# C's tiles as full float32 products in the head of a hybrid encoder layer

## The edit

C's tiles are no longer split. TensorE multiplies the raw float32 weights by the scaled x itself, 132 columns wide, as soon as each channel tile is scaled; a float32 product takes more passes than a float32r one. C's four tiles go in two pairs, (0, 1) and (2, 3), and ScalarE moves each result out, where VectorE copied and added two halves. No C weights pass through `hi` and `lo`.

The root is spread from 32 rows at a time: each of four products has 32 rows of ones and 32 rows of a narrower diagonal (96 or 160 columns). The mean is taken in ScalarE's root, not on VectorE. The last part of block 0's squares goes to TensorE by itself instead of being added to the running total first.

K's first piece is loaded before x's second block and K's second piece in its middle; the vector of rows is loaded later. Both K tiles run before block 1's sum over the partitions; block 1's root is spread after V's first channel tile. dt's products take both halves of the tokens for one channel tile before the next.

```diff
+ROWG = 32
-C_BANK = (0, 1, 6, 7)
+C_BANK = (6, 7, 0, 1)
...
-    spread = [at(f"spread{b}", [P, n, P], r5 + XAT[b] * P * 4) for b, n in enumerate(XPOS)]
+    spread = [at(f"spread{b}", [P, ROWG, n], r5 + XAT[b] * ROWG * 4) for b, n in enumerate(XPOS)]
...
-        return ps[:, 3, 0:3 * CHUNK] if b == 0 else ps[:, 4:6, 0:5 * CHUNK // 2]
+        return ps[:, 2:2 + P // ROWG, 0:XPOS[b] * ROWG]
...
+            sp.dma_start(side[:], side_d).then_inc(S("side_landed"), 16)
             sp.dma_start(cols[:], cols_d).then_inc(S("cols_landed"), 16)
-            sp.dma_start(rows[:], rows_d[0:1, :].to_broadcast((P, N_ROWS))).then_inc(S("rows_landed"), 16)
-            sp.dma_start(side[:], side_d).then_inc(S("side_landed"), 16)
-            for n in range(3):
+            for n in range(PIECE["k", 0] + 1):
                 piece(n)
             x_load(XQ)
             x_load(XQ + 1)
-            piece(3)
+            piece(PIECE["k", 1])
             x_load(XQ + 2)
             x_load(XQ + 3)
-            piece(4)
+            piece(PIECE["v", 0])
+            piece(PIECE["v", 1])
             sp.dma_start(wdt[:], wdt_d).then_inc(S("wdt_landed"), 16)
+            sp.dma_start(rows[:], rows_d[0:1, :].to_broadcast((P, N_ROWS))).then_inc(S("rows_landed"), 16)
...
+            def c_move(g):
+
+                act.wait_ge(S("piece_done"), PIECE["c", g] + 1)
+                sc.copy(craw[:, g, :], ps[:, C_BANK[g], 0:SEG]).then_inc(S("c_in"), 1)
+
             def root_x(b):
-                act.wait_ge(S("rms_mean"), b + 1)
-                sc.activation(of_block(b), of_block(b), ACT.Sqrt).then_inc(S("rms_root"), 1)
+                act.wait_ge(S("rms_summed"), b + 1)
+                act.wait_ge(S("eps_set"), 1)
+                sc.activation(of_block(b), ps[:, 2, 0:XPOS[b]], ACT.Sqrt, bias=stat[:, 15:16], scale=1.0 / D).then_inc(S("rms_root"), 1)
...
             root_x(0)
-            for n in range(3):
-                hi(n)
             for u in range(XQ):
                 h_high(u)
-            hi(3)
+            hi(PIECE["k", 0])
+            c_move(0)
+            c_move(1)
             square_x(XQ)
             square_x(XQ + 1)
-            hi(PIECE["c", 0] + LEAD)
-            hi(PIECE["c", 1] + LEAD)
+            c_move(2)
+            c_move(3)
+            hi(PIECE["k", 1])
             square_x(XQ + 2)
             square_x(XQ + 3)
+            k_move(0)
+            hi(PIECE["v", 0])
+            hi(PIECE["v", 1])
...
             def sum_squares(b, part):
 
-                total, new, n = sq[b][0], sq[b][part], b * (2 * XQ - 1) + 2 * part
+                total, new, last = sq[b][0], sq[b][part], b == 0 and part == XQ - 1
                 dve.wait_ge(S("x_squared"), b * XQ + part + 1)
+                if last:
+                    ve.tensor_tensor(new[:, 0, :], new[:, 0, :], new[:, 1, :], ALU.add).then_inc(S("sq_dve"), 1)
+                    return
...
             for part in range(XQ):
                 sum_squares(0, part)
-            mean_x(0)
             spread_x(0)
-            lo(0)
-            lo(1)
             dve.wait_ge(S("cols_landed"), 16)
-            h_block(0)
-            lo(2)
-            lo(3)
-            c_sum(0)
-            lo(LEAD)
-            sum_squares(1, 0)
-            c_sum(1)
-            c_sum(2)
-            sum_squares(1, 1)
-            sum_squares(1, 2)
-            c_sum(3)
-            sum_squares(1, 3)
-            lo(PIECE["c", 1] + LEAD)
-            mean_x(1)
+            for part in range(XQ):
+                h_part(0, part)
+            for part in range(XQ):
+                h_low(0, part)
+            lo(PIECE["k", 0])
+            lo(PIECE["k", 1])
+            for part in range(XQ):
+                sum_squares(1, part)
+            lo(PIECE["v", 0])
+            lo(PIECE["v", 1])
             spread_x(1)
...
-            for n in (PIECE["v", 0], PIECE["v", 1]):
-                lo(n)
-            h_block(1)
+            h_part(1, 0)
+            for part in range(1, XQ):
+                h_part(1, part)
+                h_low(1, part - 1)
+            h_low(1, XQ - 1)
...
-            def dt_block(b):
-
+            def dt_blocks():
+
+                for b in range(NB):
+                    take(6 + b)
                 for k in range(KT):
                     if k % QK == 0:
                         h_ready(1, k // QK)
-                    for h in (h_hi, h_lo):
-                        ins = te.matmul(ps[:, 6 + b, :], whl[:, k, :], h[:, k, b * BW:(b + 1) * BW],
-                                        start=k == 0 and h is h_hi, stop=k == KT - 1 and h is h_lo)
+                    for b in range(NB):
+                        for h in (h_hi, h_lo):
+                            ins = te.matmul(ps[:, 6 + b, :], whl[:, k, :], h[:, k, b * BW:(b + 1) * BW],
+                                            start=k == 0 and h is h_hi, stop=k == KT - 1 and h is h_lo)
...
             def c_tiles(gs):
 
                 for k in range(KT):
-                    if gs[0] == 0 and k % QK == 0:
-                        h_ready(0, k // QK)
+                    if gs[0] == 0:
+                        pe.wait_ge(S("hx_done"), k + 1)
                     for g in gs:
                         n = PIECE["c", g]
                         if k == 0:
-                            ready(n)
-                        out = ps[:, C_BANK[g], 0:2 * SEG].rearrange("p (a s) -> p a s", a=2)
-                        h = h_all[:, :, k, OWN * CHUNK - PAD:(OWN + 1) * CHUNK + PAD]
-                        w = slice(k * P, (k + 1) * P)
-                        te.matmul(out, whi[n % RING1][:, w], h, start=k == 0, stop=False, skip_group_check=True)
-                        ins = te.matmul(out, wlo[n % RAW1][:, w], h, start=False, stop=k == KT - 1, skip_group_check=True)
+                            pe.wait_ge(S(f"w_landed{n % RAW1}"), 16)
+                        ins = te.matmul(ps[:, C_BANK[g], 0:SEG], wraw[n % RAW1][:, k * P:(k + 1) * P],
+                                        xr[0][:, k, OWN * CHUNK - PAD:(OWN + 1) * CHUNK + PAD], start=k == 0, stop=k == KT - 1)
...
-            keep_warm(7, 5)
-            for gs in ((0, 1), (2,), (3,)):
+            keep_warm(7, 1)
+            for gs in ((0, 1), (2, 3)):
                 c_tiles(gs)
             k_tile(0)
+            k_tile(1)
             rms_sum(1)
-            k_tile(1)
-            rms_spread(1)
             v_rows()
             pe.wait_ge(S("wdt_lo"), 1)
-            for b in range(NB):
-                take(6 + b)
-                dt_block(b)
-                held[6 + b] = ("dt_moved", b + 1)
+            dt_blocks()
```

More of the change, by code:

```diff
@@ L246, in build_program @@
     cb = at("cb", [P, CHUNK], r2 + 24 * K)
+    ident32 = at("ident32", [P, ROWG], r2 + 24 * K + 512)
     r3 = room(2 * NT * SEG * 4 + 8 * K)
@@ L341, in halves, with sq_signals @@
         return ap.rearrange("p (a l) -> p a l", a=2)
+    def sq_signals(b, part):
+        return (0, 2 * XQ - 2)[b] + min(2 * part + 1, (2 * XQ - 2, 2 * XQ - 1)[b])
     def tiles_4(ap):
@@ L377, in _ @@
             x_load(XQ + 1)
-            piece(3)
+            piece(PIECE["k", 1])
             x_load(XQ + 2)
             x_load(XQ + 3)
-            piece(4)
+            piece(PIECE["v", 0])
+            piece(PIECE["v", 1])
             sp.dma_start(wdt[:], wdt_d).then_inc(S("wdt_landed"), 16)
-            for n in range(5, NP1):
+            sp.dma_start(rows[:], rows_d[0:1, :].to_broadcast((P, N_ROWS))).then_inc(S("rows_landed"), 16)
+            for n in range(PIECE["tile", 0], NP1):
                 piece(n)
@@ L540, in hi @@
                     act.wait_ge(S(f"w_landed{n % RAW1}"), 16 * (n // RAW1 + 1))
-                    if n >= RING1:
+                    if n - RING1 >= PIECE["k", 0]:
                         act.wait_ge(S("piece_done"), n - RING1 + 1)
@@ L731, in _ @@
             root_x(0)
-            for n in range(3):
-                hi(n)
             for u in range(XQ):
                 h_high(u)
-            hi(3)
+            hi(PIECE["k", 0])
+            c_move(0)
+            c_move(1)
             square_x(XQ)
             square_x(XQ + 1)
-            hi(PIECE["c", 0] + LEAD)
-            hi(PIECE["c", 1] + LEAD)
+            c_move(2)
+            c_move(3)
+            hi(PIECE["k", 1])
             square_x(XQ + 2)
             square_x(XQ + 3)
+            k_move(0)
+            hi(PIECE["v", 0])
+            hi(PIECE["v", 1])
             act.wait_ge(S("wdt_landed"), 16)
             sc.copy(whl[:, :, 0:HH], wdt[:]).then_inc(S("wdt_hi"), 1)
+            k_move(1)
             root_x(1)
[L746 to L751, removed]
+            hi(PIECE["tile", 0])
             for u in range(XQ, 2 * XQ):
                 h_high(u)
-            hi(PIECE["v", 0] + LEAD)
-            hi(PIECE["v", 1] + LEAD)
             v_moves()
+            for n in range(PIECE["tile", 0] + 1, PIECE["tile", 0] + LEAD):
+                hi(n)
             act.wait_ge(S("rows_landed"), 16)
```

(77 more changed lines are left out.)

6 lines of the change are left out of this document (removed).

## What the kernel has to compute

```python
h = rmsnorm(x, pre_mix_norm[i])            # x * rsqrt(mean(x*x) + EPS) * w
proj = h @ w_in[i]
z, xBC, dtf_raw, dtb_raw, q, k, v, gate_a, gate_b = _split_cols(proj, IN_SIZES)
xBC = jax.nn.silu(depthwise_conv(xBC, conv_w[i], conv_b[i]))
xs, Bm, Cm = _split_cols(xBC, (SSD_D_INNER, SSD_GN, SSD_GN))
...
y = bidirectional_ssd(xs, dt_f, dt_b, A_f, A_b, Bm, Cm) + D_skip[i][:, None] * xs
y = rmsnorm(y * jax.nn.silu(z), ssd_norm[i])
y_attn = windowed_gqa(q, k, v, attn_sink[i]) @ w_attn_proj[i]
mix = (jax.nn.sigmoid(gate_a) * (y @ w_ssd_proj[i]) + jax.nn.sigmoid(gate_b) * y_attn) @ w_out[i]
x = x + rmsnorm(mix, post_mix_norm[i])
...
```

## Where the time went without the edit

| | |
|---|---|
| time, median of 3 runs | 593.7 us (593.09 to 651.7) |
| the profiled execution's own time | 598.12 us |
| its span, slowest core (core 7) | 596.2 us |
| spans of the eight cores | 589.0 to 596.2 us |
| mean granted clock, by core | 0.981 to 0.985 |
| TensorE busy | 570.6 us (96%) |
| VectorE busy | 461.3 us (77%) |
| ScalarE busy | 348.6 us (58%) |
| TensorE waits for the sums of squares | 4.1 us, two waits |

### One profiled run, no edit

The page is one execution under the profiler, slowest core; times in us unless marked ns, Lnnn a source line. Parts: engine busy times, 40 slices in busy tenths (PEclk is TensorE's granted clock), DMA queues, the critical chain, the costliest instruction groups (busy, mean ns, idle before and its releaser), DMA issues.

```text
span 596.2 us, 8717 instructions; the slowest of 8 cores (589.0 to 596.2 us)
## 1 busy us (share of the span) xinstructions
PE 570.6 (96%) x2774; PEld 469.2 (79%) x2774; DVE 461.3 (77%) x635; ACT 348.6 (58%) x434; POOL 88.5 (15%) x99
## 2 busy tenths in 40 slices
PE   5989999999999999999999999999998799999996
PEld 2679888888888888888888888887777577888884
DVE  3987999869766776656688787778899897889792
ACT  3654445584927454542736654686597766776861
POOL 2000100753320120400400500050051000000000
PEclk9889999999999999999999999999999999999999
DMA  8952015663313112141337647446599999999950
GB/s 231 308 198 98 10 37 177 69 181 24 84 15 57 37 37 71 36 71 37 96 96 198 187 142 201 150 128 218 155 312 342 342 329 336 342 341 345 341 201 35
DMA packets 22158, 98.57 MB, mean 165 GB/s; under 512 B 2466, under 2 KB 2786, under 8 KB 16354
## 3 DMA queue, kind: packets, MB, share of 16 engines
q1 hardware_dynamic: 19730, 93.79, 48.1%
q10 hardware_dynamic: 2384, 4.23, 6.5%
HBM read 97.45 MB, written 0.56 MB: 164 GB/s over the span
## 4 chain that ended last, share of the span: by engine, by line
PE 79%; DVE 10%; issue 5%; DMA 3%; ACT 2%; DVEq 0%; SPq 0%; ACTq 0%
PE ps L1395 13%; PE ps L1397 13%; PE ps L1396 13%; PE ps L1403 8%; PE ps L1406 8%; PE ps L1404 8%; PE ps L1505 3%; DMA wraw<-wp 2%; PE ps L1519 2%; DVE llo L1267 2%; PE ps L1652 2%; PE ps L1521 2%; DVE xr L938 1%; DVE h_all L946 1%; PE ps L1538 1%
## 5 line engine op out<-in xcount | busy, mean ns | idle before, releaser
L1395 PE MATMUL ps<-h_all,whi 128*128 128x512 f32 (+1 forms) x336 | 134.8, 401 | 2.5 <-DVE wlo L960 1.3
L1397 PE MATMUL ps<-h_all,wlo 128*128 128x512 f32 (+1 forms) x336 | 131.3, 391 | 0.0
L1396 PE MATMUL ps<-h_all,whi 128*128 128x512 f32 (+1 forms) x336 | 131.1, 390 | 0.0
L1267 DVE TENSOR_TENSOR llo<-lraw,lhi 128x2048 fp32r<-128x2048 f32 x45 | 102.8, 2331 | 8.9 <-ACT lhi L809 8.7
L979 DVE SCALAR_TENSOR_TENSOR cacc<-praw,cols_sb,cacc 128x1024 f32<-128x1024 f32 x76 | 100.9, 1327 | 9.5 <-ACT cacc L602 1.7
L960 DVE TENSOR_TENSOR wlo<-wraw,whi 128x1024 fp32r<-128x1024 f32 x76 | 94.9, 1288 | 13.8 <-ACT whi L543 13.6
L543 ACT CAST whi<-wraw 128x1024 fp32r<-128x1024 f32 x76 | 77.9, 1048 | 20.2 <-DMA wraw<-wp 19.9
L809 ACT CAST lhi<-lraw 128x2048 fp32r<-128x2048 f32 x45 | 84.1, 1910 | 5.7 <-DMA lraw<-wp 3.9
L1395 PEld LDWEIGHTS ps<-h_all,whi 128*128 128x128 f32 x336 | 64.1, 191 | 17.4 <-issue 5.6
L574 ACT COPY praw<-ps 128x512 f32<-128x512 f32 x40 | 23.4, 584 | 87.3 <-PE ps L1397 87.3
L1397 PEld LDWEIGHTS ps<-h_all,wlo 128*128 128x128 f32 x336 | 63.9, 190 | 12.9
(11 more groups left out here) (259 smaller groups left out, 966.4 us busy)
## 6 DMA issues: line engine op xcount, KB each, us to landing
lraw<-wp SPq DMA_DIRECT2D x45, 1024.0 KB, 11.6
wraw<-wp SPq DMA_DIRECT2D x76, 512.0 KB, 6.1
seg<-cum_d ACTq DMA_DIRECT2D x16, 256.0 KB, 6.9
xr<-xt SPq DMA_DIRECT2D x4, 640.0 KB, 12.8
xr<-xt SPq DMA_DIRECT2D x4, 384.0 KB, 6.9
post<-post SPq DMA_DIRECT2D x2, 512.0 KB, 12.4
x_res<-x_own SPq DMA_DIRECT2D x1, 512.0 KB, 16.1
out<-result SPq DMA_DIRECT2D x2, 256.0 KB, 2.1
```

The source lines that it names most:

```text
L1267: ve.tensor_tensor(llo[m % RAW2][:], lraw[m % RAW2][:], lhi[m % RING2][:].bitcast(F32), ALU.subtract).then_inc(S("l_lo_done"), 1)
L1395: te.matmul(dst, wh[:, w], cols_(h_hi, k), start=k == 0, stop=False, skip_group_check=True)
L1396: te.matmul(dst, wh[:, w], cols_(h_lo, k), start=False, stop=False, skip_group_check=True)
L1397: ins = te.matmul(dst, wl[:, w], cols_(h_hi, k), start=False, stop=k == KT - 1, skip_group_check=True)
```

## On the chip

Run time went down by 0.71%.

The kernel after took 590.5 us, the median of seven runs, against 593.7 us. The ratio is 0.9929, 95% interval 0.9906 to 0.9952: 0.7% faster, about 4 us, where 10 us were forecast, and 590.5 us is outside the forecast range of 579.5 to 589 us. The profiled execution is the one of 590.5 us; the spans of its cores are 580.3 to 589.0 us.

The account below looks back on a forecast made before the run. VectorE was taken to set the start of the twenty TensorE-bound tiles after the first 65 us. Gains of 2.5 + 2.8 + 5 + 2.9, about 13 us, less 3 us, gave 583.5 us, range 579.5 to 589 us.

Parts of the forecast that it names:

- Block 0's scaling 2.5 us earlier: Head, block 0: two weight remainders and one addition leave the way, narrower root spread; start at 18.00 us some 2.5 us earlier.
- VectorE's relief of 4.8 us, less 2 us for K's weights landing first: Until block 1's squares are summed: two remainders (2.4 us) and C's copies and sums (2.4 us) saved; K's earlier load costs 2.
- K's second tile out of the way, 10 us become 5: Between block 1's sums (38.54 us) and scaling (48.39 us): K's second tile now runs before the sums, gaining 5 us.
- dt's reordering, 2.9 us: End of the head: dt's products follow the block's parts for both halves, leaving eight instead of twenty; 2.9 of 4.80 us.
- C's products, taken to cost TensorE what they did: C's products in the head: half as many on half the columns, more passes each; TensorE's cost unchanged.
- The 3 us taken off for what follows: Deduction of 3 us: K may again run at the low clock, and VectorE's convolutions are due 2.9 us earlier against TensorE.
- The rival named ahead: VectorE cannot follow; later x and late K weights idle TensorE up to dt: about 597 us; over 2% slower, chance 0.02.

Follow-up runs that it names:

- the edits meant to take it out of the kernel after: Kernel after with q_tok's copy ahead of the exponentials, 620.8 us; with dt's old order, 621.1 and 621.0 us; with q's transposes after tile 3's second half, 620.3 us.

## Looking back

### Why the prediction was wrong

The direction was right; the forecast of 583.5 us meant 10 us of gain, and about 4 us came (ratio 0.9929). The forecast added up 13 us for the head of the kernel, up to the end of dt's products, and took off 3 us for what follows. The head gave 7.7 us, and 3.8 us were given back before tile 4. So most of the miss lies in the head, and there in two steps: K's second tile, worth 2.8 us instead of 5, and the order of dt's products, worth 0.9 us instead of 2.9. Starts and ends below are medians of the eight cores of one profile each.

**Block 0's scaling 2.5 us earlier.** It came 1.8 us earlier. With C's full float32 products alone put into the kernel before, which takes the two weight remainders out of the way, it came 1.6 us earlier, so nearly all is the remainders.

**VectorE's relief of 4.8 us, less 2 us for K's weights landing first.** The sum was nearly right, 2.1 us where 2.8 us was forecast, but not for the reasons given. With C's full products alone, and VectorE relieved by them, block 1's squares were added up 1.5 us earlier, no more than block 0's scaling had gained. VectorE finished 2.6 us after ScalarE's last square instead of 4.4 us, but ScalarE's squares came no earlier (34.7 us, before 34.5 us), as they waited behind the weights of K's second tile. Loading K's first weights ahead, which I booked as a loss of 2 us, goes with last squares that end at 30.1 us, and the rest of the gain fits that; the order of the loads was not run alone.

**K's second tile out of the way, 10 us become 5.** From the added squares to block 1's scaling it became 4.9 us, as forecast. But the 10 us were the slowest core's, where the clock stood at the half level for 6.8 us. The other cores took 7.0 us at the full clock and 8.5 us with 3.4 us of half clock; the median was 7.7 us. So the step was worth 2.8 us. With K's tile put back between the sum and the scaling, on a chip whose clock stood at 0.81, the distance grew by 6 us and the kernel's time by 4.2 us.

**dt's reordering, 2.9 us.** It was worth 0.9 us in the whole change, and 1.3 us with that part alone. The step took for granted that TensorE has done all products but the last eight when VectorE ends its split of x. Instead V's products end only 3.3 us before that, and dt's thirty-two take 7.3 us without a gap, so some sixteen were left: TensorE itself had become the limit. V had got slower too, 11.5 us against 9.0 us. Part of that is the root's spread, now inside V: on the one core whose clock did not fall there, V took 10.1 us. The rest is a fall to the half clock on the other seven. On that one core dt's last product starts 2.3 us after the split, on the others 3.4 to 3.8 us, and before 4.6 us. So more than half of the 2 us missing here is that fall.

**C's products, taken to cost TensorE what they did.** That held, or a little better: 7.1 to 8.1 us from the first to the last of them, where the sixty-four products before took 8.5 to 10.2 us with waits among them.

**The 3 us taken off for what follows.** The size was near, 3.8 us, and that is luck, since the reasons given were others. K did not run at the low clock; V did, on seven of eight cores. VectorE's convolutions, said to be due earlier, caused no wait. What did was GpSimd's chain of small additions, which ended 0.5 us before q's transposes needed it: beside VectorE's operations in their new place it took 13.8 or 15.1 us instead of 12.5 us, and TensorE waited 1.0 or 2.3 us. The stretch from tile 2 to tile 4 then took 1.0 us longer on the three cores with the short wait, and 3.8 us longer on the five with the long one, whose clock fell to the half level behind it. dt's new order alone, put into the kernel before, brought 1.4 us at dt's end, then the same wait on all eight cores, and undisturbed cores about 2 us slower. There the stretch took 1.0 us longer with the short wait, 2.3 us with the long one and 3.8 us where the clock fell too. Without a wait, as with C's full products alone, it took 0.2 us longer. So the wait and the clock behind it are all of the lost lead. That dt's order sets off the wait is shown in the kernel before; the edits meant to take it out of the kernel after ran, in their profiles, at a clock of 0.81, where it does not occur.

The main cause of the 4 us that came: block 1's scaling started 6.7 us earlier, from K's second tile taken out from between the sum and the spread of the root (2.8 us), from ScalarE's squares no longer behind the weights of K's second tile (about 2 us, read from the traces), and from block 0's scaling starting 1.8 us earlier. dt's order brought 0.9 us more, and 3.8 us went back at q's transposes. The full products alone were worth 1.5 us of the undisturbed cores' time and about 2.5 us of the kernel's.

The rival named ahead, that VectorE cannot follow and the kernel slows to 597 us, did not happen. What could make this kernel slower was not thought of: on another chip the granted clock stood at 0.81 from about 23 to 187 us, and the kernel took 620.8 us against 608.9 us.

### What to carry to other kernels

Size a step by the medians of all cores, not by the slowest core of one profile, whose excess may be a stretch at the half clock. Before booking relief of an engine as gain, see what ended its idle time in that stretch: here VectorE had less to do and waited for ScalarE instead, whose queue was held by a load. When a step lets one engine follow another more closely, check that the first is free by then: here TensorE still had half of dt's products to do. And look behind the stage that gets faster for a side chain with little to spare, above all one on GpSimd beside a busy VectorE: a lead of 1 us more cost 1 to 4 us there.

### What the runs showed of the hardware

**GpSimd beside VectorE.** Two additions of 128x32 on GpSimd take 0.46 us when VectorE is idle and up to 2.25 us beside VectorE's remainders and convolutions, which read two operands from SBUF. The whole chain took 7.05 us where VectorE was idle for all but its start, and 12.5 to 15.1 us beside a busy one. The Trainium skill, GPSIMD Engine Reference, "Specifications", says that the two share their SBUF interfaces and contend when VectorE's instruction has two SBUF inputs. The trace agrees: with VectorE's pause of 1.9 us two pairs took 0.46 us, with a pause of 1.2 us one did.

**The half clock behind a wait.** In the kernel after, TensorE's wait of 2.3 us was followed by 3.4 us at the half clock on five cores of five, and with dt's order alone on three of five; a wait of 1.0 us on none of six. The fall cost 1.5 us.

**A clock of 0.81.** On two chips of the experiments the kernel after or variants of it ran at 0.81 from 22 to 26 us up to about 187 us in every profiled core, but for short falls to 0.5; C's full products start at 18.2 us. On one of these chips the kernel before with dt's new order alone stayed at 1.00, but for short dips to 0.5, up to 480 us, and fell to 0.81 only then, on four cores. With the first half of tile 7 moved out at 198.8 us (186.2 us in the first profile of the kernel before) the kernel after is 12.6 us behind on the low-clock chip, and its time is 11.9 us over that of the kernel before on the same chip, so the head's fall of the clock is large enough for the whole loss. The Trainium skill, TensorE: Matmul & The Clock Gate, "Seeing it yourself", tells of a peak-current limiter that takes a whole die to 13/16 of the clock once three of its cores run dense matmuls, and that depends on the data. The level agrees, 0.81. The condition does not: the kernel before, with TensorE 97 to 98% busy from 22 to 186 us on all eight cores, is at 0.98 to 1.00 there, and the kernel after had such a stretch on two chips and none in the first chip's profile.

Whether the kind of product or the earlier, gapless start draws the fall stays open. With the full products alone the clock had no such stretch in the one profile, but that was on the third chip, where the kernel after was not run beside it, and so it says nothing for or against them. What would settle it, the full products alone on one of the two low-clock chips, was not run.
